# Moving the activation tiles of a two-block transformer to other byte offsets relative to the weights

### Which function is being tuned?

```python
def swiglu(h, w1, w3, w2):
    return (jax.nn.silu(h @ w1) * (h @ w3)) @ w2
...
h = h + 0.5 * swiglu(rmsnorm(h, ffn2_norm[i]), ffn2_w1[i], ffn2_w3[i], ffn2_w2[i])
```

```python
for i in range(DEPTH_2):
    ...
    x = layer_norm(DN_ALPHA * x + m, ln1_g[i], ln1_b[i])
    x = layer_norm(DN_ALPHA * x + conv_ffn(x, ffn_w_up[i], ffn_conv_w[i], ffn_conv_b[i], ffn_w_down[i]),
                   ln2_g[i], ln2_b[i])
    gate = jax.nn.sigmoid(x @ ple_w_gate[i] + ple_b_gate[i])
    x = x + gate * (p[i] @ ple_w_proj[i])
```

### What was edited?

A helper `moved` makes a tile of n chunks, 512 words apart, that starts a given number of bytes into a buffer with 384 bytes to spare. F2, C0 and C1 get inner tiles of their own in the place of `HH` and `HL`, and the stages that used `OH` and `OL` get tiles of their own over the same memory, each with its own offset; o0, o1 and x10 keep `OH` and `OL`. All reads and writes follow.

```diff
+        def moved(mem, name, n, shift):
+            t = mem(name, [128, n * 512 + 24 * 4], F32R)
+            return t[:, shift // 4:shift // 4 + n * 512].rearrange("p (c n) -> p c n", n=512)
...
+        HIDDEN = {}
+        for n, shift in (("F2", 64), ("C0", 16), ("C1", 96)):
+            mh = Sbuf(nc, R1)
+            HIDDEN[n] = [moved(mh, f"{h}{n}", NH, shift) for h in ("HH", "HL")]
...
-        XH2, XL2 = OH, OL
+        AT = {"ffn2": 32, "x0": 64, "x20": 128, "x3": 16, "xg": 48, "x21": 192}
+        XS = {"x10": (OH, OL)}
+        for tag, shift in AT.items():
+            mO = Sbuf(nc, PH + 16896)
+            XS[tag] = [moved(mO, f"{h}{tag}", 8, shift) for h in ("XH", "XL")]
+        XS["x11"] = XS["xg"]
...
-        mp = Sbuf(nc, mX.at)
+        mp = Sbuf(nc, (mX.at + 255) // 256 * 256)
...
-                hid = (HH, HL, (st, "hid", grp))
+                hid = (*hidden(st), (st, "hid", grp))
...
+        def hidden(st):
+            return HIDDEN.get(st, (HH, HL))
...
-                e.copy(HH[:, c % NH, 0:T], t).then_inc(*s_hi.up((st, "hh", c)))
+                e.copy(hidden(st)[0][:, c % NH, :], t).then_inc(*s_hi.up((st, "hh", c)))
...
-        X0 = (XH2, XL2, "x0")
+        X0 = (*XS["x0"], "x0")
...
-                e.copy(XH2[:, k, :], HV[:, k, :]).then_inc(*s_hi.up(("x3", k)))
+                e.copy(XS["x3"][0][:, k, :], HV[:, k, :]).then_inc(*s_hi.up(("x3", k)))
```

More of the change, by code:

```diff
@@ L406, in program @@
         OH, OL = mO("OH", [128, 8, 512], F32R), mO("OL", [128, 8, 512], F32R)
-        XH2, XL2 = OH, OL
         assert mO.at <= R1
+        AT = {"ffn2": 32, "x0": 64, "x20": 128, "x3": 16, "xg": 48, "x21": 192}
[3 more added lines that the diff above has]
+            XS[tag] = [moved(mO, f"{h}{tag}", 8, shift) for h in ("XH", "XL")]
+            assert mO.at <= R1
+        XS["x11"] = XS["xg"]
         mQ = Sbuf(nc, R1)
@@ L1124, in gate @@
                 a, t = (x[:, 0:T] for x in silu_tiles(c))
+                hh, hl = hidden(st)
                 if c > 2:
@@ L1142, in gate @@
                 s_hi.wait_ge(e, (st, "hh", c))
-                e.tensor_tensor(HL[:, c % NH, 0:T], t, HH[:, c % NH, 0:T].bitcast(F32), SUB).then_inc(
+                e.tensor_tensor(hl[:, c % NH, :], t, hh[:, c % NH, :].bitcast(F32), SUB).then_inc(
                     *s_lo.up(((st, "hid", grp), c % NH)))
@@ L2072, in window_dve @@
             side.drain()
-        YX, MX, X2 = (YH, YL, "Y"), (MH, ML, "M"), (XH2, XL2, "ffn2")
+        YX, MX, X2 = (YH, YL, "Y"), (MH, ML, "M"), (*XS["ffn2"], "ffn2")
         def merge_pe(e):
@@ L2776, in layer_piece @@
             s_dv.wait_ge(e, (xt, "g", k, hf))
-            e.scalar_tensor_tensor(part(XL2[:, k, :], hf), in_h(k, hf), col(f"ln{which}_b", 8 * i + k),
-                                   part(XH2[:, k, :], hf).bitcast(F32), ADD, SUB).then_inc(
+            e.scalar_tensor_tensor(part(XS[xt][1][:, k, :], hf), in_h(k, hf), col(f"ln{which}_b", 8 * i + k),
+                                   part(XS[xt][0][:, k, :], hf).bitcast(F32), ADD, SUB).then_inc(
                 *s_lo.up((xt, k, hf), *([(xt, k)] if hf else [])))
@@ L2807, in layer_high_act @@
                 s_dv.wait_ge(e, (xt, "g", k, hf))
-                e.activation(part(XH2[:, k, :], hf), in_h(k, hf), ACT.Identity,
+                e.activation(part(XS[xt][0][:, k, :], hf), in_h(k, hf), ACT.Identity,
                              bias=col(f"ln{which}_b", 8 * i + k)).then_inc(*s_hi.up((xt, k, hf)))
@@ L2862, in first_layer_pe @@
             lin_end(e, name, X, HB, None, keys, sums_at(e, tag, xt, 0, (0, 3)))
-            lin_start(e, ("c1", "c3", "c1"), (XH2, XL2, xt), HB, ((f"C{l}", "a", 0), (f"C{l}", "b", 0), (f"C{l}", "a", 1)),
+            lin_start(e, ("c1", "c3", "c1"), (*XS[xt], xt), HB, ((f"C{l}", "a", 0), (f"C{l}", "b", 0), (f"C{l}", "a", 1)),
                       sums_at(e, tag, xt, 1, (1,)), [("c3", (f"C{l}", "b", 1)), ("c1", (f"C{l}", "a", 2))])
@@ L2892, in gate @@
                 s_dv.wait_ge(e, (st, "gated", c))
-                e.copy(HH[:, c % NH, 0:512], yu).then_inc(*s_hi.up((st, "hh", c)))
+                e.copy(hidden(st)[0][:, c % NH, :], yu).then_inc(*s_hi.up((st, "hh", c)))
                 yield
@@ L2921, in gate @@
                 s_hi.wait_ge(e, (st, "hh", c))
-                e.tensor_tensor(HL[:, c % NH, 0:512], yu, HH[:, c % NH, 0:512].bitcast(F32), SUB).then_inc(
+                e.tensor_tensor(hidden(st)[1][:, c % NH, :], yu, hidden(st)[0][:, c % NH, :].bitcast(F32), SUB).then_inc(
                     *s_lo.up(((st, "hid", grp), c % NH)))
@@ L2997, in tail_pe @@
             st, x2 = f"C{l}", f"x2{l}"
-            X2n = (XH2, XL2, x2)
+            X2n = (*XS[x2], x2)
             none, side = Steps(), Steps()
             side.add(input_pe(e, l))
-            ffn_pe(e, st, CONV, (XH2, XL2, f"x1{l}"), H2, side, none, 5, shift=lambda: layer_shift_pe(e, x2),
+            ffn_pe(e, st, CONV, (*XS[f"x1{l}"], f"x1{l}"), H2, side, none, 5, shift=lambda: layer_shift_pe(e, x2),
                    late=3)
-            lin_end(e, "c2", (HH, HL, (st, "hid", 1)), HB, range(NH), [(st, "d", 1, k) for k in LAST],
+            lin_end(e, "c2", (*hidden(st), (st, "hid", 1)), HB, range(NH), [(st, "d", 1, k) for k in LAST],
                     sums_at(e, st + "h", x2, 0, (0, 3)))
@@ L3143, in tail_dve @@
                     s_hi.wait_ge(e, ("x3", k))
-                    e.tensor_tensor(XL2[:, k, :], HV[:, k, :], XH2[:, k, :].bitcast(F32), SUB).then_inc(
+                    e.tensor_tensor(XS["x3"][1][:, k, :], HV[:, k, :], XS["x3"][0][:, k, :].bitcast(F32), SUB).then_inc(
                         *s_lo.up(("x3", k)))
@@ L3148, in tail_pool @@
             layer_pool(e, f"C{l}h", f"x2{l}")
-        X3 = (XH2, XL2, "x3")
+        X3 = (*XS["x3"], "x3")
         def gla_sp(e):
@@ L3340, in head_high_act @@
             s_dv.wait_ge(e, ("hg", c))
-            e.copy(by_tile(XH2[:, c, :]), head_chunk(c)).then_inc(*s_hi.up(("xg", c)))
+            e.copy(by_tile(XS["xg"][0][:, c, :]), head_chunk(c)).then_inc(*s_hi.up(("xg", c)))
         def head_low(e, c, what):
             s_hi.wait_ge(e, ("xg", c))
-            e.tensor_tensor(by_tile(XL2[:, c, :]), head_chunk(c), by_tile(XH2[:, c, :].bitcast(F32)), SUB).then_inc(
+            e.tensor_tensor(by_tile(XS["xg"][1][:, c, :]), head_chunk(c), by_tile(XS["xg"][0][:, c, :].bitcast(F32)), SUB).then_inc(
                 *what.up(("xg", c)))
-        GO = (XH2, XL2, "xg")
+        GO = (*XS["xg"], "xg")
         def gla_pe(e):
```

### What does the profiler show before the change?

How to read it: one execution, slowest core, us unless ns; L and a number is a source line. 1 busy time by engine, 2 the same in 40 slices (tenths; PEclk the granted TensorE clock), 3 DMA queues, 4 the chain that set the end, 5 groups by cost and what they waited for, 6 DMA issues and landing times.

```text
span 2646.5 us, 35323 instructions
## 1 busy us (share of the span) xinstructions
PE 2589.3 (98%) x14596; PEld 2218.9 (84%) x14596; DVE 1672.1 (63%) x2605; ACT 1042.1 (39%) x1682; POOL 344.5 (13%) x361
## 2 busy tenths in 40 slices
PE   7999999999999999999999999999999999999999
PEld 7999999976688888887788788888898879888887
DVE  6854755758656544536874777647765477764765
ACT  4222233234434322224562545424454355433435
POOL 1133422020001000011000050000222014000031
PEclk9999999999999999999999999999999999999999
DMA  5243344531132233322121222322332222232321
GB/s 152 89 130 106 103 141 125 161 95 37 35 125 95 85 104 110 93 80 64 40 76 56 68 88 88 96 96 81 107 110 82 78 80 74 78 119 96 92 92 64
DMA packets 292823, 244.39 MB, mean 92 GB/s; under 512 B 19885, under 2 KB 285623, under 8 KB 292663
## 3 DMA queue, kind: packets, MB, share of 16 engines
q1 hardware_dynamic: 282599, 226.49, 27.2%
q0 software_dynamic: 5616, 13.48, 1.7%
q10 hardware_dynamic: 4448, 2.16, 0.3%
HBM read 230.80 MB, written 13.40 MB: 92 GB/s over the span
## 4 chain that ended last, share of the span: by engine, by line
PE 87%; DVE 7%; ACT 3%; issue 2%; DMA 1%; POOL 1%; SPq 0%; ACTq 0%; POOLq 0%; DVEq 0%
PE ps L576 27%; PE ps L577 26%; PE ps L578 26%; DVE ul L564 1%; PE ps L2528 1%; ACT uh L549 1%; PE ps L782 1%; PE ps L2500 1%; PE ps L1599 1%; PE ps L1845 0%; PE ps L1943 0%; DVE rbuf L797 0%; PE ps L1910 0%; DVE zst L2471 0%; PE ps L2452 0%
## 5 line engine op out<-in xcount | busy, mean ns | idle before, releaser
L564 DVE TENSOR_TENSOR ul<-raw,uh 128x1024 fp32r<-128x1024 f32 (+3 forms) x416 | 525.2, 1287 | 332.0 <-ACT uh L549 331.4
L576 PE MATMUL ps<-OH,uh 128*128 128x512 f32 (+1 forms) x1736 | 645.5, 372 | 4.5 <-DVE ul L564 3.8
L578 PE MATMUL ps<-OH,ul 128*128 128x512 f32 (+1 forms) x1736 | 638.6, 368 | 0.0
L577 PE MATMUL ps<-OL,uh 128*128 128x512 f32 (+1 forms) x1736 | 638.4, 368 | 0.0
L549 ACT CAST uh<-raw 128x1024 fp32r<-128x1024 f32 (+3 forms) x416 | 412.2, 1025 | 166.3 <-PE ps L578 120.0
L576 PEld LDWEIGHTS ps<-OH,uh 128*128 128x128 f32 x1736 | 327.3, 189 | 65.1 <-DVE ul L564 5.6
L577 PEld LDWEIGHTS ps<-OL,uh 128*128 128x128 f32 x1736 | 327.4, 189 | 55.0 <-issue 1.9
L578 PEld LDWEIGHTS ps<-OH,ul 128*128 128x128 f32 x1736 | 327.3, 189 | 54.8
L577 PE MATMUL ps<-HL,uh 128*128 128x512 f32 (+2 forms) x946 | 320.3, 339 | 0.0
L576 PE MATMUL ps<-HH,uh 128*128 128x512 f32 (+2 forms) x946 | 320.0, 338 | 0.0
L576 PE MATMUL ps<-XH,uh 128*128 128x264 f32 (+1 forms) x992 | 312.2, 315 | 8.0 <-DVE Q L867 3.9
(11 more groups left out here) (457 smaller groups left out, 3695.5 us busy)
## 6 DMA issues: line engine op xcount, KB each, us to landing
raw<-in_ffn_w SPq DMA_DIRECT2D x40, 1024.0 KB, 5.1
raw<-in_ffn_w_up SPq DMA_DIRECT2D x40, 1024.0 KB, 5.0
raw<-in_ffn_w SPq DMA_DIRECT2D x32, 704.0 KB, 4.4
raw<-in_ffn_w_down SPq DMA_DIRECT2D x32, 704.0 KB, 4.4
raw<-in_w_in SPq DMA_DIRECT2D x16, 1024.0 KB, 5.8
raw<-in_gla_w_in SPq DMA_DIRECT2D x12, 1024.0 KB, 5.0
raw<-in_mla_w_o SPq DMA_DIRECT2D x8, 1024.0 KB, 4.8
raw<-in_ple_w_gate SPq DMA_DIRECT2D x8, 1024.0 KB, 5.1
```

The lines of the kernel that those rows point to most:

```text
L564: e.tensor_tensor(l, src, h.bitcast(F32), SUB).then_inc(*s_wlo.up(("unit", u)))
L576: e.matmul(o, wh, xh, start=first, stop=False)
L577: e.matmul(o, wh, xl, start=False, stop=False)
L578: return e.matmul(o, wl, xh, start=False, stop=last)
```

### How fast was the old version?

| | |
|---|---|
| time before | 2648.7 us, median of 3 runs (2647.35 to 2649.16) |
| span of the profiled execution, first to last instruction | 2646.5 us |
| TensorE (matmuls) busy | 2589.3 us, 98% of the span, 14596 instructions |
| VectorE busy | 1672.1 us, 63% |
| ScalarE busy | 1042.1 us, 39% |
| GpSimd busy | 344.5 us, 13% |
| mean granted TensorE clock | 0.995 of full speed |

### Faster or slower?

Change in run time: +0.44%.

The changed kernel takes 2656.46 us (median of 4 runs, 2655.77 to 2667.99), beside 2648.22 for the kernel before (4 runs). The ratio is 1.0044, 95% interval 1.0031 to 1.0058: slower by 8 to 15 us. The forecast was 2656.9.

A forecast was written before the change was run, and what follows sets the result against it. TensorE bounds the kernel, by matmul count times pitch. Terms of +12.2 (moved), -1.2 (inner), -2.1 (256 columns) and -0.7 us (Pp) sum to +8.2, so 2648.7 becomes 2656.9 us; range 2641.5 to 2665.5.

The forecast's parts named there:

- 256 columns: Moved tiles' 1056 matmuls of 256 columns: from 119.7 to 117.7 ns if they lose the steady pitch, -2.1 us.
- 396 inner, 256 columns: Inner tiles HH and HL at 256 columns: no steady pitch to lose, so no change.
- Pp: Pp stage, 96 matmuls moved from place 128 to 0: 233.6 to 226.7 ns, -0.7 us.
- What bounds the kernel: Whole kernel: TensorE, busy 2589.3 of 2646.5 us; a nanosecond of pitch moves the end by one per matmul.
- The moved stages at 231.0 ns: Eight-chunk tiles' 2904 matmuls of 512 columns: pitch from 226.8 to 231.0 ns, +12.2 us.
- the average of the four bounds: Moved stages' new pitch: mean of 226.7, 233.6, 231.9 and 231.1 ns is 230.8; 231.0 was taken.
- The inner tiles: F2, C0 and C1, 1386 matmuls of 512 columns: constant place but not 0, 231.9 to 231.0 ns, -1.2 us.
- Constant spacing at any offset: Rival, all 2048-byte-step tiles: they settle at 226.7 ns anywhere; -7.1 us, 2641.6 us; chance 0.17, including something still faster.
- Some offsets keep the rhythm and some don't: Rival, moved and inner 512-column stages: mean pitch 229 ns, -0.4 us, 2648.3 us; chance 0.17.
- Every place like Pp: Rival, all 512-column tiles off place 0: 233.6 ns, +19.3 us, 2668.0 us; chance 0.12.
- Placement does nothing: Rival, whole kernel: pitches differ for another reason, such as engines beside TensorE; 2648.7 us; chance 0.06.
- named windows: Middle matmul line's windows: F2 and C1 up 121.5 to 123 us, down 60.5 to 61.5, C0 up unchanged; Pp's eleven starts 2.50.

The follow-up runs named there:

- E5: Changed kernel with the inner tiles of F2, C0 and C1 back at 2112-byte steps: 2659.23 us, ratio 1.0047 to the kernel before.
- E6: Changed kernel with all eight-chunk tiles back at place 0, only the inner tiles in the change's layout: 2647.96 us, ratio 1.0006 to the kernel before.
- E1: Changed kernel with all moved and inner tiles, high and low, at place 0 (multiples of 256 bytes): 2640.66 us, ratio 0.998 to the kernel before.
- E7: Changed kernel with other offsets for high and low tiles (4 to 224 bytes, some low tiles at 0), 512 spare bytes: 2662.35 us, one run.
- E4: Changed kernel with both weight rings at place 192, some tiles at 192, the others at 0, 512 spare bytes: 2648.33 us, one run.
- E2: Changed kernel with 512 spare bytes, so the low tile has the high one's place, offsets kept: 2657.96 us, one run.

### Why was the prediction right?

Terms in us, by counts and mean distances between the starts of the records; the last two rows compare their sum with the measured ratio.

| term | predicted | after | E5 | E6 | E1 |
|---|---|---|---|---|---|
| 2904 moved, 512 columns | +12.2 | +14.4 | +14.3 | 0.0 | 0.0 |
| 1386 inner, 512 columns | -1.2 | -0.7 | 0.0 | -0.6 | -7.1 |
| 1056 moved, 256 columns | -2.1 | -2.2 | -2.0 | 0.0 | 0.0 |
| 396 inner, 256 columns | 0 | +0.2 | 0.0 | +0.2 | +0.9 |
| 96 Pp | -0.7 | -0.5 | -0.5 | -0.5 | -0.5 |
| sum, with the unmoved stages | +8.2 | +11.3 | +11.8 | -1.0 | -6.9 |
| by the ratio | | 8 to 15 | 9 to 16 | -0.8 to 4.0 | -8 to -3 |

- *What bounds the kernel*: right. A nanosecond of pitch is a nanosecond of the end for each matmul; the sums agree with the centres of the ratios to within 3 us. Only E1's gain was partly lost again, to waits for VectorE's low parts.
- *The moved stages at 231.0 ns*: right in kind, too small in size. The mean went from 227.1 to 232.1: F2's 1056 matmuls at 233.2 and the 1056 of xg and C1's up projection at 232.1 lie in the upper part of the range, and the average of the four bounds gave them too little: +14.4 us, where the forecast had +12.2. On their means the stages of the changed kernel kept within the bounds 226.7 and 233.6; E7's 238.0 shows that they are no limits of the hardware.
- *The inner tiles*: 231.5 on the mean, against a forecast of 231.0 and some 232 before. F2 gained, C1 lost. The 231.8 that the prediction reads for C0 comes from the window that ends early; 232.2 is its pitch.
- *256 columns*: right on the mean, 117.9 against a forecast of 117.7, with stages from 115.7 to 119.7.
- *Pp*: at place 0 it runs at 228.2 on the mean, not 226.7. It does settle, as forecast; the term left out the nine matmuls at 231.1 ns ahead of it.
- *The agreement with 2656.9 us* is closer than the terms: the sum was some 3 us short. The median of four runs stands 8.2 us above that of before, the ratio's centre 11.6. Agreement to half a microsecond is luck: mechanism and sign were right, the moved stages' term 2.2 us short, and the clock alone makes runs of one kernel differ by several microseconds.
- *Constant spacing at any offset*: refuted by E6 and by the inner windows after; its 2641.6 us is near E1's 2640.66, since at place 0 the constant step does pay.
- *Some offsets keep the rhythm and some don't*: no moved 512-column stage, after or in E7, kept 226.7; the lowest was x20 at 229.0. Offsets do differ, but none is as good as place 0.
- *Every place like Pp*: true of F2's up projection and C1's inner tiles, not of F2's inner tiles (230.4) and x20 (229.0).
- *Placement does nothing*: refuted by E1 to E5 and E7, where stages change pitch as their tiles or weights move. The rule cited from the Trainium skill, "TensorE: Matmul & The Clock Gate", Part 2, LDWEIGHTS step, has the weights' loads take nothing from the moving operand's reads; E4 moved the weights and left C0's up tile where it was, and changed its pitch from 226.7 to 229.0 ns, which that rule does not lead one to expect. Whether the loads are what collides with the reads is not shown.

Of the named windows, F2's second up (121.5 to 123 forecast) came out at 123.24 and C1's down (60.5 to 61.5) at 61.56, both just above; C0's up stayed, and Pp's eleven starts took 2.51 for 2.50.

### What carries over to other kernels?

Where TensorE is the bound and matmul follows matmul, read the pitch of each stage from windows, and compare stages of one shape: a few nanoseconds between them can be a matter of placement, as here. Put the moving tiles, high and low parts alike, and all their chunks at the same place relative to the weights (here multiples of 256 bytes apart); chunks of 2112 bytes cost 5 ns for each 512-column matmul against chunks of 2048 at the place of the weights, while a constant step at another place is no cure (E6). Then look for the next engine that is late, and check offsets by a run, not by a rule, for 256 columns above all.

### What was not expected?

- Many stages settle at one of a few values: 226.7, 228.9, 231.1, 233.3 and (E7) 238.0 ns at 512 columns, 120.0, 117.8 and 113.3 at 256. Three times these, the length of one triple, is 680, 687, 693, 700, 714, 360, 353 and 340 ns: multiples of 6.67 ns, 16 cycles at 2.4 GHz. Means in between occur too (230.4 in F2's inner tiles, 232.2 in C1's second half). That stages lock into a rhythm of such steps is a reading of these values, not shown by a run of its own; why they would is open.
- The same tile at the same place can lock differently. E2's xg tile (48 and 48) has C1's second half at 229.9 ns, but in the first half six starts take 1.40 us, 233.3 ns:

```profile
2276.27 0.40 PE L591 MATMUL ps<-XHxg,uh 128*128 128x512 f32 x1
...
2277.67 0.40 PE L591 MATMUL ps<-XHxg,uh 128*128 128x512 f32 x1
```

- What is best at 512 columns is nearly the worst at 256: place 0 gives 226.7 and 120.0 ns, most other places 229 to 233 and 113 to 119; place 4 (E7) is the worst at both, 238.0 and 123.2.
- Two kernels with one layout in a stage repeat its pitch nearly exactly: the starts of F2's second up projection are 233.35 ns apart on the mean both after and in E5. What differs between executions is, as far as these traces show it, mostly the stretches with the low clock.
